# Half rows of the output weights on ScalarE's DMA queue, and head outputs evacuated behind the transposed probabilities

### What is the reference?

```python
proj = rmsnorm(x, norm_w) @ w_in
sb_q, sb_k, sb_v, fx_q, fx_k, fx_v, f_logit, m_q, gate = split(proj)
sb_out = stick_breaking_attention(sb_q, sb_k, sb_v)      # 8 heads, causal
fx_out = forgetting_attention(fx_q, fx_k, fx_v, cumsum(log_sigmoid(f_logit + b_forget)))
m_k, m_v = split(rmsnorm(mem, mem_norm_w) @ w_mem_kv)
m_out = memory_attention(m_q, m_k, m_v)                  # 4 heads, 256 memory tokens
y = concatenate([sb_out, fx_out, m_out])                 # 1280 wide
y = head_rmsnorm(y) * out_norm_w * silu(gate)
out = rmsnorm(x + y @ w_out, final_norm_w)
```

### What was edited?

The two functions that load and store the half rows of the output weights, 30 transfers in all, move from SyncE's program to ScalarE's, with the same waits, at the same ticks; there they stand ahead of the tick's evacuations. And in each tick that ends a group, `output_lo` on ScalarE and `output` on VectorE move behind the copies of the transposed probabilities and the small pieces of that tick.

```diff
# SyncE
-            def load_w_out_half(i):
...
-            def store_w_out_half(i):
...
                     if i == split + 2:
                         store_w_out(j)
-                for n, half in enumerate(W_OUT_HALF):
-                    if i == half.load:
-                        load_w_out_half(n)
-                    if i == half.store:
-                        store_w_out_half(n)
                 for q in DONE[i]:
                     piece_end(q)
# ScalarE
+            def load_w_out_half(i):
+                x, n = W_OUT_HALF[i], halves_before(i)
+                if n:
+                    act.wait_ge(wo_half_out[x.place], 32 * n)
+                if x.place == 0:
+
+                    if x.load // UNITS > 2:
+                        act.wait_ge(sb_p, sb_no(UNITS * (x.load // UNITS)))
+                    act.wait_ge(small_done, small_of("N3", 0, x.load // UNITS - 2) + 1)
+                else:
+
+                    act.wait_ge(fx_max, fx_no(UNITS * (x.load // UNITS) + UNITS // 2))
+                act.dma_start(wo_half_rows[x.place][0], w_out[wo_rows_of(x.j), x.c * CW:(x.c + 1) * CW]).then_inc(wo_half_in[x.place], 16)
+
+            def store_w_out_half(i):
+                x = W_OUT_HALF[i]
+                raw, hi = wo_half_rows[x.place]
+                act.wait_ge(wo_lo, len(W_OUT_AT) + i + 1)
+                act.dma_start(wo_dram[x.j, 0, :, x.c * CW:(x.c + 1) * CW], hi).then_inc(wo_half_out[x.place], 16)
+                act.dma_start(wo_dram[x.j, 1, :, x.c * CW:(x.c + 1) * CW], raw).then_inc(wo_half_out[x.place], 16)
...
                 for n, x in enumerate(W_OUT_HALF):
+                    if i == x.load:
+                        load_w_out_half(n)
                     if i == x.split:
                         w_out_half_hi(n)
+                    if i == x.store:
+                        store_w_out_half(n)
                 if i in SPREAD_AT:
                     spread_scales(SPREAD_AT[i], 0, 2)
                 for q in READ[i]:
                     evacuate(q)
                     split_next(q)
-                if i in OUT_AT:
-                    output_lo(OUT_AT[i])
                 for n in T_AT[i]:
                     upper_part(n)
                 for n in SMALL_AT[i]:
...
+                if i in OUT_AT:
+                    output_lo(OUT_AT[i])
# VectorE
                 for n in Y_AT[i]:
                     y_lo(n)
-                if i in OUT_AT:
-                    output(OUT_AT[i])
                 for n in T_AT[i]:
                     lower_part(n)
                 for n in SMALL_AT[i]:
                     finish_small(n)
...
+                if i in OUT_AT:
+                    output(OUT_AT[i])
                 if i < N_UNITS and UNIT[i].kind == "sb":
                     stick(i)
```

### Where does the old version spend its time?

How to read it: one execution, slowest core, us unless ns; L and a number is a source line. 1 busy time by engine, 2 the same in 40 slices (tenths; PEclk the granted TensorE clock), 3 DMA queues, 4 the chain that set the end, 5 groups by cost and what they waited for, 6 DMA issues and landing times.

```text
span 846.5 us, 12264 instructions
## 1 busy us (share of the span) xinstructions
PE 808.9 (96%) x4244; PEld 677.2 (80%) x4244; DVE 580.2 (69%) x1207; ACT 479.0 (57%) x938; POOL 251.8 (30%) x382
## 2 busy tenths in 40 slices
PE   8999997999999999999999999999999998999996
PEld 7677786887878788887878888887887876878884
DVE  5745555666586876867797776778667685774575
ACT  5755665655755555675555567565556682542231
POOL 1135613225134333413533241353223111420000
PEclk9999999999999999999999999999999999999998
DMA  7125551111413041231304123130313298052432
GB/s 300 51 75 160 187 226 75 38 51 57 143 50 75 26 137 50 59 118 50 76 26 137 51 72 103 50 76 25 137 51 74 83 343 296 27 172 75 175 125 99
DMA packets 35533, 88.95 MB, mean 105 GB/s; under 512 B 3592, under 2 KB 11784, under 8 KB 34448
## 3 DMA queue, kind: packets, MB, share of 16 engines
q1 hardware_dynamic: 35472, 88.17, 31.5%
HBM read 57.72 MB, written 21.53 MB: 94 GB/s over the span
## 4 chain that ended last, share of the span: by engine, by line
PE 77%; DVE 11%; ACT 5%; issue 3%; POOL 3%; DMA 1%; SPq 0%; DVEq 0%; ACTq 0%; POOLq 0%
PE banks L743 13%; PE banks L745 13%; PE banks L744 13%; PE banks L784 9%; PE banks L884 7%; PE banks L904 4%; PE banks L903 4%; PE banks L871 4%; PE banks L870 4%; DVE work L1535 2%; PE banks L924 2%; DVE pT L1572 1%; POOL w_parts L1296 1%; DVE work L1538 1%; DMA work<-in_x 1%
## 5 line engine op out<-in xcount | busy, mean ns | idle before, releaser
L743 PE MATMUL banks<-hT,w_parts 128*128 128x512 f32 x576 | 241.3, 419 | 9.5 <-DVE fx_heads L1463 3.7
L745 PE MATMUL banks<-hT,w_parts 128*128 128x512 f32 x576 | 226.2, 393 | 0.0
L744 PE MATMUL banks<-hT,w_parts 128*128 128x512 f32 x576 | 226.0, 392 | 0.0
L1572 DVE TENSOR_TENSOR pT<-banks,pT 128x512 fp32r<-128x512 f32 x208 | 112.0, 564 | 98.6 <-ACT pT L1095 96.7
L1095 ACT ACTIVATE pT<-banks 128x512 fp32r<-128x512 f32 x208 | 96.6, 496 | 144.4 <-PE banks L884 143.5
L743 PEld LDWEIGHTS banks<-hT,w_parts 128*128 128x128 f32 x576 | 108.9, 189 | 26.4 <-DVE fx_heads L1463 4.4
L745 PEld LDWEIGHTS banks<-hT,w_parts 128*128 128x128 f32 x576 | 108.4, 188 | 24.3
L1296 POOL TENSOR_TENSOR w_parts<-w_raw,w_parts 128x1024 fp32r<-128x1024 f32 x37 | 88.8, 2399 | 115.6 <-ACT w_parts L998 115.6
L744 PEld LDWEIGHTS banks<-hT,w_parts 128*128 128x128 f32 x576 | 109.3, 190 | 12.7
L1535 DVE TENSOR_TENSOR_SCAN work<-work 128x639 f32<-128x639 f32 (+3 forms) x64 | 91.8, 1434 | 6.5 <-POOL work L1304 6.5
L1071 ACT ACTIVATE work<-banks 128x512 f32<-128x512 f32 (+2 forms) x96 | 47.5, 495 | 82.7 <-PE banks L871 73.9
(11 more groups left out here) (213 smaller groups left out, 1380.7 us busy)
## 6 DMA issues: line engine op xcount, KB each, us to landing
w_raw<-in_w_tiles SPq DMA_DIRECT2D x37, 512.0 KB, 3.9
hT<-wo_dram SPq DMA_DIRECT2D x16, 512.0 KB, 8.0
fx_heads<-fx_heads SPq DMA_DIRECT2D x8, 512.0 KB, 7.2
negL<-negL_dram SPq DMA_DIRECT2D x8, 512.0 KB, 7.5
yT_dram<-silu SPq DMA_DIRECT2D x8, 512.0 KB, 5.1
sb_heads<-sb_heads SPq DMA_DIRECT2D x8, 512.0 KB, 7.6
negL<-yT_dram SPq DMA_DIRECT2D x8, 512.0 KB, 4.8
work<-in_x SPq DMA_DIRECT2D x6, 512.0 KB, 6.6
```

Of the source, the lines that this page charges most:

```text
L743: pe.matmul(o, w[:, 0, k, :], hT[:, 0, k, tok], start=(k == 0), stop=False)
L744: pe.matmul(o, w[:, 0, k, :], hT[:, 1, k, tok], start=False, stop=False)
L745: mm = pe.matmul(o, w[:, 1, k, :], hT[:, 0, k, tok], start=False, stop=(k == KT - 1))
L1572: dve.tensor_tensor(pT[:, n % 3, 1, cols], banks[:, T_BANK + n % 2, cols], pT[:, n % 3, 0, cols].bitcast(F32), ALU.subtract).then_inc(t_lo, 1)
```

### How fast was the old version?

| | |
|---|---|
| median of three runs | 848.94 us |
| the profiled execution | 848.25 us |
| its span | 846.5 us |
| granted TensorE clock, mean | 0.993 |
| TensorE matmuls busy | 808.9 us, 96% |
| VectorE busy | 580.2 us, 69% |
| ScalarE busy | 479.0 us, 57% |
| GpSimd busy | 251.8 us, 30% |
| TensorE's share of the chain that ended last | 77% (VectorE 11%, ScalarE 5%) |

### What did the forecast say?

TensorE was taken to bound the kernel, busy 96% of the span at a granted clock of 0.993. The sum was 848.9 + 2 = about 850.8 us, range 847.3 to 853.8.

### Did it help?

Change in run time: +0.80%.

The changed kernel takes 856.32 us (median of 7, 853.48 to 858.60), the kernel before in the same rounds 848.25 us (847.33 to 849.94): 8.1 us slower by these medians, where 850.8 us was forecast with a range of 847.3 to 853.8. Over all executions on record, 29 of the changed kernel with a median of 855.23 us, the ratio is 1.0080, 95% interval 1.0058 to 1.0101, which is 6.8 us (4.9 to 8.6). From here on a difference in us beside a ratio is worked out from that ratio, and can differ from the difference of the two medians by up to 1.3 us.

What follows compares the result with a forecast made beforehand.

Steps and rivals of the forecast that it cites:

- the six waits on which it put the loss: TensorE's six exposed waits at the attention-times-values matmul, 8.4 us before: may lose 0.4 to 1.1 us each, about 2 us net.
- released by whichever comes last: Next group's first values matmul needs low part and head output; the output becomes last, release going from about 2.0 to 2.4-3.6 us.
- some given back: At the six exposed values-matmul waits, an unsized part of the loss returns, leaving about 2 us.
- all other groups hide it: At group ends, most of the 40 groups were said to hide the later release behind projections; no loss charged.
- an issue costs ScalarE 0.37 to 0.65 us: The 30 half-row transfers on ScalarE: some 15 us of issues in all, but ScalarE is 57% busy, so 0.3 us charged.
- their semaphores are met by then: On ScalarE, the moved half-row transfers find their semaphores already met; covered by the 0.3 us charge.
- little comes back through the weight waits: TensorE's waits on projection weights total 2.4 us; moving transfers off SyncE's queue recovers little of them.
- The sum itself: Whole kernel: 848.9 + 2 = about 850.8 us, range 847.3 to 853.8; chance of slower 0.45.

### Why was the prediction right in its direction and wrong in its size?

The main cause: of 6.8 us (ratio 1.0080 over all executions; 8.1 us by the medians of seven), the new order of the head outputs costs 4.4 us (with it alone the kernel took 852.31 against 847.50 us, ratio 1.0052), and three pairs of stores of half rows, those issued in tick 13 of the 16 ticks of a forgetting phase, hold ScalarE at a bad moment and cost 2.8 us (with these six transfers alone on ScalarE it took 850.08 against 847.94 us, ratio 1.0033). The changed kernel with these six given back to SyncE took 851.69 us, 4.2 us more than the kernel before. The other 24 transfers cost nothing that shows (847.79 against 847.94 us, ratio 1.0000, interval 0.9987 to 1.0013). The sum of 7.2 us agrees with the 6.8 us within the intervals.

The forecast was slower by about 2 us, and slower it was, but partly by luck: the six waits on which it put the loss got shorter, and the loss came from terms that it put at nothing or nearly so.

- **That the next values matmul is released by whichever comes last, and that this becomes the head output: right.** TensorE's wait for the low part of the probabilities, 8.4 us, became a wait of 10.9 us for the output (ten times) plus 2.0 us for the low part (twice). In a memory phase the output used to run beside the transposes; put behind them and the low part, it made the next product start 2.13 us after the transposes instead of 1.50 us, about one output (0.68 us) more.
- **That the loss falls on the six waits that the kernel before showed, 0.4 to 1.1 us each with some given back, about 2 us, and that all other groups hide it: this step failed, in place and in size.** The six waits didn't lose: together they went from 8.4 to 7.7 us. The loss fell on four groups of the two memory phases, the short ones at the start, in which TensorE had waited for nothing: in the changed kernel at 105.32, 114.48, 124.26 and 151.63 us, about 0.5 us of idle each and 0.6 to 0.8 us of delay, 2.8 us together. In the kernel before, these four matmuls started 0.14 to 0.15 us after VectorE had finished the low part, with no slack to hide an output of 0.68 us. With the new order in the memory phases alone the kernel lost 3.4 us, ratio 1.0040; with it everywhere, 4.4 us. A list of waits shows where slack is negative; it doesn't show where it is zero.
- **That an issue costs ScalarE 0.37 to 0.65 us, met by idle time, 0.3 us in all: this term was mis-sized, 0.3 against 2.8 us, by six of the 30.** The price of an issue was read from the end of the trace alone. In tick 13 SyncE has just issued two copies of keys and a store of 512 KB, and the second store of the pair then took 1.81 to 2.71 us to issue. The kernel before already showed it in that very tick: SyncE's first issue of the pair took 1.90, 2.65 and 2.73 us in the three phases, and no values matmul waited there. On ScalarE it stands ahead of the evacuations that feed VectorE: in the last of the three ScalarE's arithmetic stood 2.47 us, and TensorE waited 2.05 us for the next values matmul's input, in the second 1.57 and 1.14 us; the first cost TensorE no such wait.
- **That ScalarE's other issues hide in its idle time and their semaphores are met by then: right, but for one wait that cost nothing.** The 24 transfers outside tick 13 took 0.33 to 0.46 us an issue, and with them alone on ScalarE the waits of TensorE for the values stayed at 8.4 us. Before the load at 224.03 us ScalarE's arithmetic did stand 0.70 us, until an earlier store had landed and the load was issued.
- **That little comes back through the weight waits: right.** They went from 2.4 to 2.1 us.
- **The sum itself** leaves out its own 0.3 us: 848.9, 2 and 0.3 us are 851.2 us, not 850.8. And six waits at 0.4 to 1.1 us each are 2.4 to 6.6 us, so the 2 us rest on an amount given back that has no number. Neither decides the outcome.
- **What the sum left out: the clock.** With the order alone, at the same granted clock of 0.993, the kernel took 850.34 us (2 executions) against 847.50 us (6 executions): 2.8 us, what the four late groups add up to. The rest of the 4.4 us goes with a lower mean clock, 0.9918 over 6 executions against 0.9934 over 14; that the new order lowers the clock isn't shown. Why the kernel with only ScalarE's issues moved (853.26 us) ran at 0.989 in all 4 executions stays open: until 157 us, where its first moved transfer is issued, it does what the kernel before does, and by 145 us its trace had already lost 1.1 us at the low clock. The kernel with 24 of these 30 transfers had the clock of the kernel before.

The Trainium skill, DMA: Bandwidth & Descriptors, section "Issuing engines are not separate DMA queues", says that starting transfers from several engines saves only the sequencer's time to start them, which is usually small beside the transfer. The trace agrees with the first half, as moving the issues gained nothing; for the second half, 2.71 us of issue is not small beside the 5.1 us in which stores of this kind land (median of 12, from issue to landing).

The Trainium skill, Perfetto Trace Analysis, section "DMA Instruction — HWDGE (DVE, Sync)", says that the span which the profile shows for an instruction that starts a transfer is the sequencer's: waiting for the descriptor generator's lock and using it, before the sequencer is free for its next instruction. The trace agrees, with 2.47 us in which ScalarE did nothing beside an issue of 2.71 us. SyncE issued nothing in that time (its last issue ended at 510.35 us), so what held this one stays open; no run here tried it.

### What carries over to other kernels?

Work that releases a buffer belongs in the gap in which its engine would otherwise wait for the next input, not behind that input; before moving it, measure the time from the last input to the next consumer, also where the consumer shows no wait. Before giving a transfer to an engine that computes, read how long that very issue took on the old queue, tick by tick: here SyncE hid an issue of 2.7 us, and ScalarE handed it on to VectorE and TensorE behind it.

### What did the runs show of the hardware?

- The issue of one store of half a row took 0.33 to 0.46 us in most ticks; in tick 13 one issue of each pair took 1.55 to 3.06 us, on whichever engine it stood. On SyncE it was the first of the pair (1.90 to 2.73 us in the kernel before, 3.06 us at most, with the other 24 transfers on ScalarE), on ScalarE the second (1.55 to 2.71 us), behind a first one of 0.33 us.
- Executions of one kernel differ in their mean granted clock by small steps, and time follows: the kernel before took 846.35 us at 0.995 (median of 4), 847.50 us at 0.993 (of 6) and 849.86 us at 0.989 (one). Of these 14 executions the six at 0.993 lie within 0.9 us, all within 3.9 us. On the other chip, at 0.993, the medians were 847.36 us for the kernel with 24 transfers moved, 849.69 us for the one with six and 847.84 us for the kernel before.
